# Weight places and the order of weight casts in a two-layer encoder trunk on eight cores

### What is the reference?

```python
D_MODEL, SEQ, DEPTH, D_FF, PLE_DIM = 1024, 512, 2, 2816, 256

def reference(x, p, ...):            # x (1, 512, 1024), float32
    h = x
    for i in range(DEPTH):
        h = h + 0.5 * swiglu(rmsnorm(h, norm_gains[i, 0]), w_ffn_in[i, 0], w_ffn_out[i, 0])
        hn = rmsnorm(h, norm_gains[i, 1])
        if i % 2 == 0:               # first layer: all tokens attend to all, 8 heads
            h = h + diff_attention(hn, a_w_qkv, a_w_o, ...)
        else:                        # second layer: a window of 8 rows x 16 columns, 16 heads
            h = h + neighbourhood_attention(hn, b_w_qkv, b_w_o, ...)
        h = h + 0.5 * swiglu(rmsnorm(h, norm_gains[i, 2]), w_ffn_in[i, 1], w_ffn_out[i, 1])
        gate = sigmoid(rmsnorm(h, norm_gains[i, 3]) @ w_ple_gate[i] + b_ple_gate[i])
        h = h + gate * (p[i] @ w_ple_proj[i])
    return h
```

### What was edited?

Three things. (1) Four more places for raw chunks from the second attention on: three "more" places (two of them over the norm's buffers `sum_sq`, `square` and `side`, one beside `x_f`), which join the round of places, and a fourth "beside" place over `x_f`, used once. Two users of `square` take other buffers instead. (2) In the first attention's last step (t = 7) ScalarE and VectorE split chunks only up to the one ahead of the output projection; the next block's first chunk, which was cast and subtracted there, is now split behind the last head's output chain, in `wo_act` and `wo_dve`. (3) In ScalarE's program of the first attention the casts of the value chunks `KQV[0, "kq", 1] + 2` and `+ 3` stand ahead of the first head sums' logarithm and not behind it.

```diff
@@ module level @@
 FIRST_PLACES = RAW_PLACES[-RING_OUT:] + [("beside", i) for i in range(BESIDE)]
+MORE = 3
+RAW_PLACES += [("more", i) for i in range(MORE)]
+ROUND = FIRST_PLACES + RAW_PLACES + [("beside", BESIDE)]
...
-    return ("tmp", at[1]) if at[0] == "beside" else at
+    return {"beside": ("tmp", at[1]), "more": ("once", at[1] + 1)}.get(at[0], at)
...
-    elif _n < N_EARLY + len(FIRST_PLACES):
-        _at = FIRST_PLACES[_n - N_EARLY]
+    elif _n < N_EARLY + len(ROUND):
+        _at = ROUND[_n - N_EARLY]
     else:
-        _at = RAW_PLACES[(_n - N_EARLY - len(FIRST_PLACES)) % len(RAW_PLACES)]
+        _at = RAW_PLACES[(_n - N_EARLY - len(ROUND)) % len(RAW_PLACES)]
@@ trunk @@
         inv_rms = place("inv_rms", (P, S), F32)
+        more_at = [-(-cursor[0] // 64) * 64]
+        w_more = [place(f"w_more{i}", (P, SLOT), F32, more_at) for i in range(MORE - 1)]
         sum_sq = place("sum_sq", (P, S), F32)
         square = [place(f"square{i}", (P, S), F32) for i in range(2)]
         side = [place(f"side{i}", (P, W), F32) for i in range(N_SIDE)]
...
+        own_square = place("own_square", (P, HALF), F32, [c_own[0]])
...
+        w_more.append(place(f"w_more{MORE - 1}", (P, SLOT), F32, [c[0] - DT * W2 * 4 + DT * XF * 4 + SLOT * 4]))
+        w_beside.append(place(f"w_beside{BESIDE}", (P, SLOT), F32, [c[0] - DT * W2 * 4]))
...
-        w_in.update({("beside", i): w_in["tmp", i] for i in range(BESIDE)})
+        w_in.update({("beside", i): w_in["tmp", i] for i in range(BESIDE + 1)})
+        w_in.update({("more", i): w_in["once", i + 1] for i in range(MORE)})
@@ chunks_ahead @@
             if t + 3 < DT:
                 return KQV[0, "kq", t + 3]
-            return N_WO - 1 if t + 1 < DT else N_WIN
+            return N_WO - 1
@@ attention_a_act @@
             values_act(act, 0)
+            split_hi(act, KQV[0, "kq", 1] + 3)
             head_rsqrt_act(act, 0, 0)
-            split_hi(act, KQV[0, "kq", 1] + 3)
             qk_high_act(act, 0)
@@ query_norm_act, query_sum_dve, own_norm_act @@
-            act.activation(square[0][:], ps[:, Q_BANK, :], ACT.Square).then_inc(q_squared, 1)
+            act.activation(h_t[:], ps[:, Q_BANK, :], ACT.Square).then_inc(q_squared, 1)
...
-            dve.tensor_reduce(out=q_sum[:], in_=heads_of(square[0][:]), axis=mybir.AxisListType.X,
+            dve.tensor_reduce(out=q_sum[:], in_=heads_of(h_t[:]), axis=mybir.AxisListType.X,
...
-            act.activation(square[0][:], h_t[:], ACT.Square, accum_out=own_sums[:, i:i + 1]
+            act.activation(own_square[:], h_t[:], ACT.Square, accum_out=own_sums[:, i:i + 1]
@@ stream(n), SyncE @@
                     if PLACE[n] == ("beside", 2):
                         sp.wait_ge(h_own_ready, 1)
+                    if PLACE[n] == ("beside", 3):
+                        sp.wait_ge(chunk_done, KQV[1, "k", DT - 1] + 1)
+                elif PLACE[n][0] == "more" and RAW_BEFORE[n] is None:
+
+                    sp.wait_ge(h_new, H0["out", 2] + DT)
+                    sp.wait_ge(inv_ready, 3 * 5 + 3)
+                    sp.wait_ge(chunk_done, N_SPLIT + ONCE)
                 elif before is not None and not CHUNKS[before][1] and PLACE[n][1] == 0:
```

More of the change, by code:

```diff
@@ L306, in trunk @@
         side = [place(f"side{i}", (P, W), F32) for i in range(N_SIDE)]
+        assert more_at[0] <= cursor[0]
         extra = [cursor[0] + 8 * DT * 4]
@@ L372, in trunk @@
         w_spare_xw = place(f"w_spare{LATE + 2}", (P, SLOT), F32, [c[0] - DT * W2 * 4 + DT * XF * 4])
+        w_more.append(place(f"w_more{MORE - 1}", (P, SLOT), F32, [c[0] - DT * W2 * 4 + DT * XF * 4 + SLOT * 4]))
+        w_beside.append(place(f"w_beside{BESIDE}", (P, SLOT), F32, [c[0] - DT * W2 * 4]))
         g_win = [place(f"g_win{i}", (P, W), F32, c) for i in range(2)]
+        spare_end = c[0] - 2 * W * 4 - DT * W2 * 4 + DT * XF * 4 + 2 * SLOT * 4
         u_win = [place(f"u_win{i}", (P, W), F32, c) for i in range(2)]
+        assert c[0] >= spare_end, (c[0], spare_end)
         gate_at = [c[0]]
@@ L531, in raw_of @@
                 return w_beside[part][:]
+            if i == "more":
+                return w_more[part][:]
             if i == "tmp":
```

### What does the profiler show before the change?

The page is one execution under the profiler, slowest core; times in us unless marked ns, Lnnn a source line. Parts: engine busy times, 40 slices in busy tenths (PEclk is TensorE's granted clock), DMA queues, the critical chain, the costliest instruction groups (busy, mean ns, idle before and its releaser), DMA issues.

```text
span 1038.6 us, 14710 instructions; the slowest of 8 cores (1032.4 to 1038.6 us)
## 1 busy us (share of the span) xinstructions
PE 1021.6 (98%) x5682; PEld 844.0 (81%) x5682; DVE 504.7 (49%) x1022; ACT 474.3 (46%) x896; POOL 177.8 (17%) x89
## 2 busy tenths in 40 slices
PE   8999999999999999999999999999999999999996
PEld 7788888888888888877889999999999999365331
DVE  5622212223111121688847999675899964133001
ACT  5523223322233233477746766556876564134101
POOL 0544444443454333200000000000000000000000
PEclk9999999999999999999999999999999999999999
DMA  8423322322333433234465786687898697997997
GB/s 227 146 88 102 101 87 96 102 82 70 88 97 85 108 114 84 98 112 112 132 204 187 249 256 204 179 241 258 275 329 293 207 285 266 315 328 235 314 335 253
DMA packets 57749, 190.62 MB, mean 184 GB/s; under 512 B 6736, under 2 KB 7632, under 8 KB 57680
## 3 DMA queue, kind: packets, MB, share of 16 engines
q1 hardware_dynamic: 54880, 183.88, 56.1%
q10 hardware_dynamic: 2800, 5.80, 2.1%
HBM read 189.40 MB, written 0.26 MB: 183 GB/s over the span
## 4 chain that ended last, share of the span: by engine, by line
PE 91%; DMA 4%; DVE 2%; ACT 1%; issue 1%; POOL 1%; SPq 0%; ACTq 0%; DVEq 0%
PE ps L631 19%; PE ps L638 13%; PE ps L643 13%; PE ps L639 13%; PE ps L632 8%; PE ps L1957 7%; PE ps L1690 2%; DMA w_spare<-in_w 2%; PE ps L1703 2%; PE ps L1225 1%; PE ps L1060 1%; PE ps L1149 1%; PE ps L1261 1%; PE ps L1262 1%; PE ps L1263 1%; PE ps L1433 1%
## 5 line engine op out<-in xcount | busy, mean ns | idle before, releaser
L557 ACT CAST w_hi<-w_raw 128x1024 fp32r<-128x1024 f32 (+2 forms) x232 | 221.1, 967 | 185.3 <-PE ps L643 172.3
L562 POOL TENSOR_TENSOR w_lo<-w_raw,w_hi 128x1024 fp32r<-128x1024 f32 (+2 forms) x81 | 176.2, 2185 | 249.6 <-ACT w_hi L557 249.6
L562 DVE TENSOR_TENSOR w_lo<-w_raw,w_hi 128x1024 fp32r<-128x1024 f32 (+2 forms) x151 | 168.6, 1134 | 6.0 <-ACT w_hi L557 5.9
L638 PE MATMUL ps<-x_hi,w_hi 128*128 128x512 f32 x416 | 165.2, 397 | 2.4 <-DVE x_lo L729 2.4
L639 PE MATMUL ps<-x_lo,w_hi 128*128 128x512 f32 x416 | 161.6, 389 | 0.0
L643 PE MATMUL ps<-x_hi,w_lo 128*128 128x512 f32 x416 | 161.6, 392 | 0.0
L631 PE MATMUL ps<-xw,w_hi 128*128 128x368 f32 x352 | 99.1, 358 | 0.4 <-DVE w_lo L562 0.4
L631 PE MATMUL ps<-xw_g,w_hi 128*128 128x368 f32 x352 | 99.0, 358 | 0.1
L631 PE MATMUL ps<-act_w,w_hi 128*128 128x368 f32 x352 | 98.6, 357 | 0.0
L638 PEld LDWEIGHTS ps<-x_hi,w_hi 128*128 128x128 f32 x416 | 78.2, 188 | 18.7 <-ACT w_hi L586 2.7
L643 PEld LDWEIGHTS ps<-x_hi,w_lo 128*128 128x128 f32 x416 | 78.1, 188 | 18.2 <-DVE w_lo L598 0.2
(11 more groups left out here) (238 smaller groups left out, 1524.4 us busy)
## 6 DMA issues: line engine op xcount, KB each, us to landing
w_raw<-in_w SPq DMA_DIRECT2D x254, 512.0 KB, 6.0
w_raw<-in_w SPq DMA_DIRECT2D x40, 384.0 KB, 3.9
w_spare<-in_w SPq DMA_DIRECT2D x29, 512.0 KB, 17.4
w_raw<-in_w SPq DMA_DIRECT2D x32, 320.0 KB, 3.2
bias_a<-in_bias_a ACTq DMA_DIRECT2D x16, 192.0 KB, 2.6
w_tmp<-in_w SPq DMA_DIRECT2D x6, 512.0 KB, 6.1
w_once<-in_w SPq DMA_DIRECT2D x4, 512.0 KB, 7.1
gains_x<-in_x ACTq DMA_DIRECT2D x3, 512.0 KB, 12.1
```

What stands on the lines that cost most here:

```text
L557: act.copy(w_buf[i][1][:, 0:size], raw_of(n)[:, 0:size]).then_inc(hi_ready, 1)
L562: eng.tensor_tensor(w_buf[i][2][:, 0:size], raw_of(n)[:, 0:size], w_buf[i][1][:, 0:size].bitcast(F32), ALU.subtract).then_inc(done, 1)
L638: pe.matmul(ps[:, bank, :], hi, x[0], start=first, stop=False)
```

### How long did it take before?

| | before |
|---|---|
| median of 3 runs | 1038.0 us (1037.88 to 1038.11) |
| the profiled execution's own time | 1040.44 us |
| its span, slowest core (4) | 1038.6 us |
| spans of all cores | 1032.4 to 1038.6 us |
| mean granted TensorE clock | 0.997 (cores 4, 7), 0.999 to 1.000 (others) |
| TensorE matmul busy | 1021.6 us (98%) |
| VectorE / ScalarE / GpSimd busy | 504.7 / 474.3 / 177.8 us |
| memory read | 189.40 MB, 183 GB/s over the span |

### Did it help?

New time over old: 0.9929, so faster.

| | before | after |
|---|---|---|
| median | 1037.94 us (4 runs) | 1031.03 us (4 runs) |
| ratio, 95% interval | | 0.9929 [0.9915, 0.9943] |
| profiled execution's own time | 1040.44 us | 1030.96 us |
| spans of the cores | 1032.4 to 1038.6 us | 1025.8 to 1029.2 us |
| TensorE busy, slowest core | 1021.6 us (98%) | 1017.5 us (99%) |

The kernel is 6.9 us faster. One of the four executions after ran in a slower state (1063.98 us, two pairs of cores at a granted clock of 0.95 and 0.98), and the ratios, here and in the experiments, leave such executions out.

What follows compares the result with a forecast made beforehand. TensorE, busy 98% of the slowest core's span, was taken as the bound. Gaps of 1.0 + 1.9 + 1.2 + 2.9 = 7.0 us, kept as 6.6, took 1038.0 to 1031.4 us, range 1029.4 to 1034.0.

Steps and rivals of the forecast that it cites:

- weights that come late near the end: Near the end TensorE waits 1.7 and 1.2 us for weights; four more places give 6.3 us of lead, removing all 2.9 us.
- a wait for the last head's squared output: First attention: the sum for the last head's output waits 1.9 us behind ScalarE's weight transfer and cast; claimed gone.
- 1.2 of lower clock behind it: After the last head's wait the granted clock averages 0.91 over 7 us and 0.95 over 20; 1.2 of some 1.6 us counted.
- a wait for one low part of the values: First attention: one weight chunk's subtraction on GpSimd comes 1.0 us late; casting ahead of the logarithm removes it all.
- the second gap: The last head's output sum waits 1.9 us; not all cores have it in full, so 6.6 of 7.0 us was kept.
- the unused time: Second attention: DMA engines busy 0.80 of 36 us, so about 7 us of transfer time unused while the queue awaits a place.
- the forecast's way to no gain: Shared memory already limits second-attention transfers, so no lead forms; the second gap becomes another wait; about 1037 us.
- ScalarE had room for the two casts ahead of the logarithm: First attention: the casts move into an idle stretch of ScalarE; the attention chain, delayed about a microsecond, feeds much later work.

### Why the forecast of the total was right and its terms were not

The prediction put 6.6 us on three gaps of TensorE: weights that come late near the end (2.9), a wait for the last head's squared output (1.9, and 1.2 of lower clock behind it), and a wait for one low part of the values (1.0), less 0.4 because not every core has the second gap in full. The kernel got 6.9 us faster (1037.94 to 1031.03 us). The main cause is the four weight places: with them alone the stretch from the second attention's output projection to the last matmul fell from 88.9 us (mean of eight cores) to 83.6, and the kernel took 0.9961 of the time. All eight cores show it: 88.3 to 89.9 us before, 83.6 on each after. The value casts gave 1.7 us, and the next block's cast 0.5 to 1.0. That the total came out is luck: the terms for the weights and the low part were too small by about 3 us together, and the one between them too large by 2 or more.

**Places: the mechanism held, the size did not.** Transfers did fill the unused time: over the same work of the second attention the DMA engines' share went from 0.80 (921 to 957 us) to 0.95 (913 to 949 us) on core 4, and every wait for weights was gone. That it is the lead of the transfers was shown by adding one place instead of four: the stretch fell by 1.6 us (88.9 to 87.3 on the mean), which is one 512 KB chunk at 330 GB/s, and waits remained. The first half of the forecast's way to no gain, that memory shared by eight cores is already at its limit, fell with it. The missed step is the reading of 2.9 us from the rows of waits: the stretch shrank by 4.9 us on that core. The last chunks of the gate (the product at the end of the second layer) in the kernel before, core 4 (start us, us, operation, idle before), took this:

```profile
1023.26 1.08 PE L1957 MATMUL ps<-w_raw,x_o 128*64 128x512 f32 x4 [0.18 <-DVE x_o L1983]
1024.98 1.08 PE L1957 MATMUL ps<-w_spare,x_o 128*64 128x512 f32 x4 [0.65 <-DMA w_spare<-in_w]
...
1030.09 1.08 PE L1957 MATMUL ps<-w_spare,x_o 128*64 128x512 f32 x4 [0.21 <-DMA w_spare<-in_w]
1031.35 1.08 PE L1957 MATMUL ps<-w_spare,x_o 128*64 128x512 f32 x4 [0.18 <-DMA w_spare<-in_w]
1032.59 1.08 PE L1957 MATMUL ps<-w_spare,x_o 128*64 128x512 f32 x4 [0.16 <-DMA w_spare<-in_w]
```

and the same eight chunks after the change, core 4, in one row:

```profile
1013.95 7.09 PE L1971 MATMUL ps<-w_raw,x_o 128*64 128x512 f32 x32
```

A chunk is four of these matmuls. Without waits the eighth chunk started 1020.01 - 1013.95 = 6.06 us after the first (the row merges them; 1020.01 is that matmul's own start in the trace), 0.87 us a chunk. Before, the last two steps took 1.26 and 1.24 us, 0.37 to 0.39 more, of which the rows show 0.18 and 0.16 as idle: four matmuls are listed with 1.08 us, but the engine could have taken the next chunk after about 0.87, and those 0.2 us count as busy. Over the eight chunks the starts give 1032.59 - 1023.26 = 9.33 us for seven steps, against 6.06: 3.3 us lost, where the idle notes of these steps add up to 1.7. The 2.9 us were eight waits; with 0.2 us hidden in each they come to some 4.5 of the 4.9. The Trainium skill says where this comes from in "Perfetto Trace Analysis", section "Tensor Engine Instruction (MATMUL, LD_WEIGHTS)": the end shown for a matmul is computed from its size, not observed. The trace agrees, with 0.2 us hidden in each wait.

**Value casts: again the size.** That ScalarE had room for the two casts ahead of the logarithm was right. With this part alone the stretch to the next head sums took 13.4 us, and 15.1 before. The list of waits had 1.0 us, but two low parts were late. In the kernel before, core 4, GpSimd started at 413.29 and its first low part was wanted at about 416.1 (first line GpSimd's, then TensorE's):

```profile
413.29 5.80 POOL L562 TENSOR_TENSOR w_lo<-w_raw,w_hi 128x1024 fp32r<-128x1024 f32 x2 [15.02 <-ACT w_hi L557]
...
416.46 0.35 PE L1261 MATMUL ps<-w_hi,x_hi 128*128 128x256 f32 x1
...
419.14 0.38 PE L1261 MATMUL ps<-w_hi,x_hi 128*128 128x256 f32 x1 [1.03 <-POOL w_lo L562]
```

The product with the first low part began 2.73 us after the queries' product before it (413.73), against 2.36 after the change (411.51 to 413.87): 0.37 us, which the list of waits doesn't have. The second came 419.14 - 417.59 = 1.55 us after its predecessor, where the step is 0.35: 1.20 us. After the change GpSimd works from 407.67, 6 us ahead of the first use (ScalarE's lines, then GpSimd's):

```profile
406.55 1.99 ACT L571 CAST w_hi<-w_raw 128x1024 fp32r<-128x1024 f32 x2
408.44 0.85 ACT L1376 ACTIVATE sq_a<-ps,eps 128x696 f32<-128x696 f32 x1
...
407.67 4.76 POOL L576 TENSOR_TENSOR w_lo<-w_raw,w_hi 128x1024 fp32r<-128x1024 f32 x2 [11.63 <-ACT w_hi L571]
```

**The next block's cast: the wait was real, its worth was not.** The wait went on every core. In the changed kernel, core 4, the output is copied and squared at once and the three casts come after its logarithm:

```profile
532.40 0.31 ACT L1523 COPY o_raw<-ps 128x184 f32<-128x184 f32 x1 [1.60 <-PE ps L1513]
532.74 0.36 ACT L1525 ACTIVATE o_sq<-o_raw 128x184 f32<-128x184 f32 x1
...
534.66 2.92 ACT L571 CAST w_hi<-w_raw 128x1024 fp32r<-128x1024 f32 x3
```

But with this part alone the kernel took 0.9995 of the time (interval 0.9986 to 1.0004, so at most 1.5 us), and the changed kernel with only this cast returned to its old place was 1.0 us slower, with a wider interval, where the forecast had 3.1. Two steps failed. First, the clock. The 1.2 us were read from one core of one execution. That core did lose it: it took 337.3 us from the last output's sum to the second attention, and the seven others 335.6. But of the four cores of that execution with the wait, only core 4 (1.9 us) went to a mean of 0.91 and 0.95; core 0 (1.3 us) lost nothing in that stretch either, and cores 2 (1.8 us) and 7 (1.5 us) kept the full 2.4 GHz through the same 27 us:

```profile
535.00:542.00 7.00, 5.16 (x33) 4.88 (x32) 1.99 (x3) 3.62 (x7) 0.00 (x0) 1.00 1.01 333
542.00:562.00 20.00, 20.00 (x137) 20.00 (x136) 13.06 (x32) 11.56 (x24) 0.00 (x0) 1.00 0.65 226
```

These are the rows of core 2 before. In all, five profiled executions have the old order of this cast, with 20 cores that waited. Three of the 20 lost 1.7 us to the clock behind the wait, those with the longest waits (1.9, 1.9 and 2.2 us), and each was the slowest core of its execution; the 17 with 1.3 to 1.8 us did not. So the term is real where it strikes, 1.7 us and not 1.2, but not every execution pays it. Why the totals show even less than these three suggest stays open. Second, something given back. The late cores, which set the time of the slowest, had the wait; once they don't, they run 0.8 to 1.5 us longer to the second attention than early cores do, with a new wait there of 0.5 to 1.2 us. That is the other half of the forecast's way to no gain, a gap that turns into another wait. In the changed kernel, core 3 (a wait of TensorE between 825 and 872 us, and a step of the chain of waits between 780 and 825 us):

```profile
PE ps L645 <- DVE act_w L955: 1.1, 1, 1.1
...
811.52 8.43 DMA w_raw<-in_w
```

In the changed kernel with this cast returned to its old place, late cores took 335.6 to 336.1 us to the second attention; with the whole change all eight late cores of two executions took 336.4 to 337.1. That the changed kernel's late cores give back part of the time is shown. It doesn't follow this part alone: with the four places alone one core that had the wait took 336.5, and with this part alone the latest core took 335.6. That it is because weights of the third block's feed-forward arrive no earlier for a late core than they did, as the 8.43 us transfer in the chain suggests, is argued only.

**Adding up.** By the stretches a late core gains 1.7 + 0.5 to 1.0 + 5.0, 7.2 to 7.7 us, more where the clock had fallen, and an early one 1.7 + 5.0 = 6.7 us; 6.9 were measured. The ratios of the three parts alone multiply to 0.9934, and the whole change measured beside one of them gave 0.9918 [0.9899, 0.9938]: within the error, some 2 us, nothing shows that the parts depend on each other.

### What carries over to other kernels?

Size a wait by the starts of the work around it, against a stretch of the same work that runs without waits: the idle time that a profile lists for TensorE was 2.9 us where the stretch shrank by 4.9, and one late low part was not in the list of waits. In a stretch limited by transfers a further place is worth one chunk's transfer time (1.6 us here) until the waits are used up, so the lost time over that figure estimates how many places are wanted (some 5 us over 1.6, three to four; two and three were not tried). A wait that only cores already running late have, or a fall of the clock on one of eight, is to be looked for on the other cores and in other executions before it is counted, and the next wait of a late core can take back much of what it gains.

### What did the runs show of the hardware that was not expected?

VectorE stood still behind GpSimd. Before the change its two operations on the heads' gains took 5.16 us while GpSimd wrote the low parts (413.29 to 419.09 us); after it, with GpSimd done at 412.43, the same two took 1.07 us. Core 4, before and then after:

```profile
414.14 5.16 DVE L1398 SCALAR_TENSOR_TENSOR qk_a<-qk_a,head_gains,sq_a 128x512 f32<-128x512 f32 x2
```

```profile
413.22 1.07 DVE L1412 SCALAR_TENSOR_TENSOR qk_a<-qk_a,head_gains,sq_a 128x512 f32<-128x512 f32 x2
```

The Trainium skill, "SBUF — State Buffer", section "SBUF: two separate sides", names a port pair of VectorE and GpSimd that one operation holds for its whole length; the two durations agree. It cost nothing here: even before the change the chain behind it ended on ScalarE at 422.86 us, and TensorE took its result up at 429.14. GpSimd's own subtractions took 2.9 us each beside VectorE's and 2.4 us after the change.

The 256-column products of the values had a step of 0.353 us for three on 8 of the 32 cores profiled with the old order of the casts, and 0.340 on the other 24; with the new order all 32 cores had the shorter stretch. The granted clock was 1.00 for both. What makes the difference stays open.
